# Reordered cross-attention entry, earlier closing sums, and the decay behind the value copies in a two-layer encoder trunk

**Profiler page.** The page is one execution under the profiler, slowest core; times in us unless marked ns, Lnnn a source line. Parts: engine busy times, 40 slices in busy tenths (PEclk is TensorE's granted clock), DMA queues, the critical chain, the costliest instruction groups (busy, mean ns, idle before and its releaser), DMA issues.

```text
span 3818.2 us, 54223 instructions; the slowest of 8 cores (3810.4 to 3818.2 us)
## 1 busy us (share of the span) xinstructions
PE 3647.2 (96%) x18832; PEld 1769.8 (46%) x18832; DVE 1798.3 (47%) x2716; ACT 1386.5 (36%) x2431; POOL 524.5 (14%) x696
## 2 busy tenths in 40 slices
PE   6999999999998999999989999999999989999998
PEld 2445444444554544444434444444455545444443
DVE  4554522226777653313365644223277775523225
ACT  3235410115776462010342354110267754520104
POOL 0002100000443120000111021000014431200002
PEclk9999999999999999999999999999999999999999
DMA  5326021211121511221364340121212116011212
GB/s 123 56 45 100 1 45 34 43 35 34 23 41 30 95 26 23 38 40 34 94 193 65 65 70 12 36 42 34 45 23 44 25 34 111 1 34 34 45 34 89
DMA packets 59130, 190.32 MB, mean 50 GB/s; under 512 B 2928, under 2 KB 23536, under 8 KB 42992
## 3 DMA queue, kind: packets, MB, share of 16 engines
q0 software_dynamic: 34496, 142.62, 22.0%
q1 hardware_dynamic: 24368, 44.23, 3.6%
HBM read 312.67 MB, written 16.78 MB: 86 GB/s over the span
## 4 chain that ended last, share of the span: by engine, by line
PE 81%; DVE 8%; ACT 5%; issue 4%; POOL 1%; DMA 1%; DVEq 0%; SPq 0%; ACTq 0%; POOLq 0%
PE ps L558 32%; PE ps L479 12%; PE ps L433 7%; PE ps L504 7%; PE ps L719 5%; PE ps L674 5%; PE ps L797 5%; PE ps L364 2%; PE ps L619 2%; DVE hT_sb L383 2%; DVE F_sb L853 1%; ACT L886 1%; ACT F_sb L886 1%; ACT B_sb L356 1%; PE ps L634 1%
## 5 line engine op out<-in xcount | busy, mean ns | idle before, releaser
L558 PE MATMUL ps<-hT_sb,slot 128*128 128x512 bf16 x5632 | 1218.2, 379 | 0.0
L558 PEld LDWEIGHTS ps<-hT_sb,slot 128*128 128x128 bf16 x5632 | 551.1, 98 | 664.5
L564 ACT ACTIVATE F_sb<-ps 128x512 f32<-128x512 f32 x352 | 210.3, 597 | 1410.6 <-PE ps L558 1398.0
L566 DVE TENSOR_TENSOR aT_sb<-ps,F_sb 128x512 bf16<-128x512 f32 x352 | 243.1, 692 | 944.7 <-PE ps L558 929.7
L479 PE MATMUL ps<-aT_sb,slot 128*128 128x512 bf16 x2048 | 443.3, 379 | 0.0
L433 PE MATMUL ps<-aT_sb,slot 128*128 128x512 bf16 x1792 | 400.8, 382 | 2.7 <-DVE B_sb L841 2.7
L797 PE MATMUL ps<-hT_sb,slot 128*128 128x512 bf16 x1536 | 359.7, 379 | 36.7 <-ACT F_sb L809 22.7
L1313 POOL DMA_DIRECT2D slot<-wp x140 | 82.2, 588 | 2168.4 <-PE ps L558 1218.9
L504 PE MATMUL ps<-hT_sb,slot 128*128 128x512 bf16 x1536 | 348.0, 386 | 23.2 <-DVE hT_sb L383 11.3
L479 PEld LDWEIGHTS ps<-aT_sb,slot 128*128 128x128 bf16 x2048 | 200.4, 98 | 241.6
L483 DVE TENSOR_TENSOR xT_sb<-ps,xT_sb 128x512 f32<-128x512 f32 x256 | 177.2, 692 | 264.3 <-PE ps L479 264.3
(11 more groups left out here) (122 smaller groups left out, 3358.1 us busy)
## 6 DMA issues: line engine op xcount, KB each, us to landing
slot<-wp POOLq DMA_DIRECT2D x124, 1024.0 KB, 9.1
xT_sb<-xT SPq DMA_DIRECT2D x7, 2048.0 KB, 16.8
outT<-xT_sb SPq DMA_DIRECT2D x7, 2048.0 KB, 7.4
slot<-wp POOLq DMA_DIRECT2D x16, 768.0 KB, 9.9
F_sb<-memT SPq DMA_DIRECT2D x4, 1024.0 KB, 13.0
xT_sb<-xT SPq DMA_DIRECT2D x8, 256.0 KB, 5.6
hT_sb<-xT SPq DMA_DIRECT2D x1, 2048.0 KB, 13.1
F_sb<-xT SPq DMA_DIRECT2D x1, 2048.0 KB, 22.4
```

Source lines behind the costliest of these rows:

```text
L558: P.pe(lambda e, kc=kc, pb=pb, co=co, ts=ts: e.matmul(psb[pb][:], lhsT=slot[:, kc, co:co + 128], rhs=hT[:, kc, ts], start=(kc == 0), stop= ...
L564: P.act(lambda e, pa=pa, fs=fs: e.activation(out=Fp[fs], in_=psb[pa][:], func=AF.Silu), reads=[("ps", pa)], writes=[("F", fs)])
L566: P.dve(lambda e, pbk=pbk, fs=fs, lc=lc, ts=ts: e.tensor_tensor(out=aT[:, lc, ts], in0=psb[pbk][:], in1=Fp[fs], op=ALU.mult), reads=[("ps" ...
```

**Old kernel.**

| what | value |
|---|---|
| median of 3 executions | 3819.69 us |
| profiled execution, its time | 3819.86 us |
| its span on the slowest core | 3818.2 us (cores 3810.4 to 3818.2 us) |
| TensorE matmul busy | 3647.2 us (96%) |
| VectorE busy | 1798.3 us (47%) |
| ScalarE busy | 1386.5 us (36%) |
| GpSimd busy | 524.5 us (14%) |
| chain that ended last | TensorE 81%, VectorE 8%, ScalarE 5%, issue 4% |

**Reference program.**

```python
def hgrn2_mixer(h, w_in, w_out, g_norm, lb):
    q, f, i, og = jnp.split(h @ w_in, 4, axis=-1)
    q = jax.nn.silu(q)
    g = lb + (1.0 - lb) * jax.nn.sigmoid(f)
    k = 1.0 - g
    logg = jnp.log(g)
    # scan over chunks, per head, b = cumsum(logg) inside the chunk:
    #   o = (q * exp(b)) @ state + causal(q k decay) @ i
    #   state = exp(b_last) * state + (k * exp(b_last - b))^T @ i
    o = rmsnorm(o, g_norm)                       # per head
    return (o * jax.nn.silu(og)) @ w_out

def memory_cross_attn(h, mem_n, w_q, w_kv, w_o): # mem_n = rmsnorm(mem, norm_mem)
    q = h @ w_q
    k, v = jnp.split(mem_n @ w_kv, 2, axis=-1)
    p = jax.nn.softmax(q @ k^T * X_HEAD_DIM ** -0.5)
    return (p @ v) @ w_o

def swiglu(h, w_in, w_out):
    a, b = jnp.split(h @ w_in, 2, axis=-1)
    return (jax.nn.silu(a) * b) @ w_out
```

**Patch.** Six moves; the arithmetic stays as it is.

- The memory's RMSNorm runs in earlier quarters of the output projection before it, each layer with its own quarters, and its root lies in buffer 10 in place of 9.
- In layer 1 the load of the memory is issued inside the last full period, behind the powers of the last unit, and no longer behind that period.
- The cross-attention's ring of PSUM banks is set before the last tile of the recurrence's output projection, starts at bank 3 and is not reset at the entry; the first deferred part of the last tile's norm comes between the keys and the fold.
- The copies of the folded values begin on VectorE and no longer on ScalarE.
- In a period, the decay of the state for the first chunk (`start_state`) comes behind the two value copies (`e_i`).
- In a period, the second closing sum (`sumsq(1)`) comes ahead of the second gate block (`d_f(e, 1)`).

```diff
@@ -595,11 +595,11 @@
 
     TM = [(Bp[8 + c // 2][:, (c % 2) * 256:(c % 2) * 256 + 256], ("B", 8 + c // 2)) for c in range(8)]
 
-    def mem_parts(l):
+    def mem_parts(l, at):
         mn = Norm(lambda c: memf[:, c, :], "g_mem%d" % l, MEM, lambda c: ("F", c // 2),
-                  lambda c: memn[:, c, :], lambda c: ("F", 4 + c // 4), 9, TM)
-        return {(2, 3): lambda: mn.squares(range(8)), (3, 0): lambda: mn.sums(),
-                (3, 1): lambda: mn.apply(range(4)), (3, 2): lambda: mn.apply(range(4, 8))}
+                  lambda c: memn[:, c, :], lambda c: ("F", 4 + c // 4), 10, TM)
+        return {at[0]: lambda: mn.squares(range(8)), at[1]: lambda: mn.sums(),
+                at[2]: lambda: mn.apply(range(4)), at[3]: lambda: mn.apply(range(4, 8))}
 
     def copy_out(k, out, src, scale, reads, writes):
         if k % 2 == 0:
@@ -646,17 +646,17 @@
                     psb[pb][:], lhsT=vT[:, 2 * h + dd, mc * 128:(mc + 1) * 128], rhs=slot[:, 2 * h + dd, :],
                     start=(dd == 0), stop=(dd == 1)),
                     reads=[stok, ("B", 8 + h)], writes=[("ps", pb)])
-            copy_out(j, VW[:, j, p * 512:(p + 1) * 512], psb[pb][:], 1.0, [("ps", pb)], w_tok(j))
+            copy_out(j + 1, VW[:, j, p * 512:(p + 1) * 512], psb[pb][:], 1.0, [("ps", pb)], w_tok(j))
             if j % 2 == 1:
                 yield
 
     def xa_stage(take, free, g_next):
         S_BANKS, T_BANKS, O_BANKS = [0, 1, 2, 3], [4, 5], [6, 7]
-        ps_state["ring"] = list(range(8))
         scale = 1.0 / 16.0
         for p in range(2):
             xa_chan(*take(), p, kT, lambda d0: [("F", 6 + d0 // 4)], scale, 1)
             free()
+        flush(1)
         for p in range(2):
             xa_fold(*take(), p)
             free()
@@ -733,7 +733,7 @@
                 scores(k, vw)
                 if vw is not None:
                     free()
-            if 1 <= k < 6:
+            if 1 <= k < 5:
                 ps_state["ring"] = T_BANKS
                 flush(1)
             if 2 <= k < 4:
@@ -1034,13 +1034,14 @@
                 sumsq(0)
             if m is not None:
                 powers(m)
+            if m == NU - 1:
+                xa_mem(seq)
             if d is not None:
                 d_i(d, 0)
             if b is not None:
                 close(b, 0)
             if m is not None:
                 queries(m)
-                start_state(m)
             if b is not None:
                 square(1)
             if d is not None:
@@ -1048,6 +1049,8 @@
                 logs(d)
                 d_i(d, 1)
                 e_i(d, 1)
+            if m is not None:
+                start_state(m)
             if e is not None:
                 p1 = units[e][0]
                 if p1 not in wts:
@@ -1064,14 +1067,14 @@
                 finish(b, 0)
             if d is not None:
                 scan(d, 0)
+            if b is not None:
+                sumsq(1)
             if e is not None:
                 d_f(e, 1)
             else:
                 drain(n, 1)
             if n == -1:
                 flush()
-            if b is not None:
-                sumsq(1)
             if m is not None:
                 outer(m, 0)
             if b is not None:
@@ -1133,20 +1136,18 @@
             if not tail:
                 held = (take(), take())
                 spec = lambda tt: norm_x(g_next, tt, (8, 9, 8, 10)[tt], (TH3, TH2, TH3, TB)[tt])
-                tail["out"] = OutNorm(held, 8, spec, extra=mem_parts(l))
+                tail["out"] = OutNorm(held, 8, spec, extra=mem_parts(l, ((2, 1), (2, 2), (2, 3), (3, 0))))
             tail["out"].quarter(n - NU + 2, (0, 2, 3, 5).index(pos))
 
         for n in range(-2, NU + 1):
             period(n)
             if n == NU - 2:
                 free(2)
-            if n == NU - 1:
-                xa_mem(seq)
+        ps_state["ring"], ps_state["n"] = [3, 4, 5, 6, 7, 0, 1, 2], 0
         for q in range(4):
             tail["out"].quarter(NT - 1, q)
         tail["out"].close()
         free(2)
-        ps_state["ring"] = list(range(8))
 
     steps = []
     outs = []
@@ -1288,7 +1289,7 @@
                             extra = {}
                             if conv:
                                 xa_mem(seq)
-                                extra = mem_parts(l)
+                                extra = mem_parts(l, ((1, 1), (1, 3), (2, 1), (2, 2)))
                             pair = (take(), take())
                             late = 10 if conv else 7
                             o = OutNorm(pair, nkc, lambda tt: norm_x(g, tt, (8, 9, 8, late)[tt], (TG, TB)[tt % 2]),
```

**Effect.** The kernel now needs 0.86% less time.

| | before | changed |
|---|---|---|
| median time | 3819.26 us (4 runs) | 3785.95 us (4 runs) |
| ratio, 95% interval | | 0.9914 (0.9892 to 0.9937) |
| span of the profiled execution | 3818.2 us | 3784.2 us |
| TensorE matmul busy | 3647.2 us | 3647.8 us |
| chain that ended last | TensorE 81%, VectorE 8%, issue 4% | TensorE 85%, VectorE 5%, issue 3% |

What follows compares the result with a forecast made beforehand. The prediction took TensorE, busy 96% of the span, to set the end, with only idle time to win. Its terms, 11.7 + 2 + 5 + 3 = about 21 us, less some 3 us, gave 18 us: 3802 us, range 3788 to 3815.

Steps and rivals of the forecast that it cites:

- The value copies, forecast at 5 us: Folded value product: 10.5 us of waits for ScalarE copies; with the first copy on VectorE half is taken, 5 us.
- The recurrence, forecast at 3 us: Recurrence periods: earlier copies and closing sums gain at most 15 us, mostly returning as read-out waits; 3 us counted.
- That TensorE's idle time is all there is to win: Whole kernel: TensorE is busy 96% of the span, so only its idle time can be won.
- The entry, forecast at 13.7 us: Cross-attention entry: fresh banks and earlier memory norm remove 11.7 us of waits; shorter waits at the memory sums give 2 us.
- The 3 us taken off for new waits: Whole kernel: some 3 us subtracted from the summed gains for waits that the change newly creates.
- The way to a slower kernel: Recurrence: decay beside GpSimd's product stretches VectorE's chain 0.4 us in 28 periods, entry waits move later; 11 us added, 3831 us.

**Why the prediction was wrong in size and right in kind.**

The forecast was 3802 us, 18 us faster; the kernel became 33.3 us faster, 3785.95 us.

Main cause of the 33.3 us: TensorE, which sets the end, stood idle less and ran at half its clock less at the entry and inside of the cross-attention, and the periods of the recurrence became 0.3 us shorter. Of the 34.0 us by which the span shrank, 14.4 us lie between the keys and the SwiGLU (7.6 us of idle time and 6.7 us of clock), 8.2 us in front of the keys at the start and behind the convolution, and 11.5 us in the two recurrences and the entries behind them; of these 6.9 us are shorter periods.

The step that failed most is the recurrence's: forecast at 3 us, it gave 11.5 us on top of the other moves. The value copies, forecast at 5 us, gave 9.0 us on top of the entry. These steps are differences of times, each taken against the kernel before as it ran beside it: 12.8 us for the entry alone, 21.8 us for the entry with the value copies (from a single time), 33.3 us for the whole change.

- **The recurrence, forecast at 3 us.** The prediction said that VectorE's chain sets the period, that its order changes and its work doesn't, and that TensorE's shorter waits would therefore come back as others. The waits did come back in part: 26.7 us fewer in front of the gate and query blocks, 10.8 us more in front of the later read-out, 4.7 us more in front of the state products. Wrong was that the chain keeps its length. The second decay took 0.82 us on VectorE in place of 1.13 us, since GpSimd's closing product, behind whose end it ends by 0.28 us in every kernel, now ended 0.3 us earlier. Four periods took 74.08 us in place of 75.35 us, and 28 periods 516.5 us in place of 523.4 us. That is 6.9 us and not 0.32 us x 28 = 9 us, since some periods, above all of the second sequence, gained less. Against the kernel with the entry and the copies alone, whose periods were longer, it is 8.1 us (524.6 us there); the rest of this step lies at the recurrence's end (2.9 us in the profiled executions, 1.7 us of them one slow stretch fewer).
- **That both recurrence moves share the work** was neither forecast nor expected. With the closing sum moved alone four periods took 74.07 us, with the decay moved alone 74.18 us, with both 74.08 us: either is enough. By themselves the decay made the kernel 7.6 us faster, and the sum some 5 us by five of its six times, with an interval that holds no change (ratio 0.9994, 0.9981 to 1.0007).
- **The value copies, forecast at 5 us.** The wait that the forecast halved shrank from 10.5 to 6.5 us, 4 us, as it said. It left out two things: the wait in front of the attention's output product fell as well, by 2.3 us, and the wait for the copies was cut into two pieces of at most 1.0 us. With the entry reordered the clock had fallen behind the whole wait in 28 of 32 stages (four on each of the eight cores); behind the pieces it fell in 2 of 32, and in the changed kernel in none. Alone the copies gave 7.6 us, 6.2 us of it idle time.
- **That TensorE's idle time is all there is to win** left out the clock. TensorE ran the same 3588 matrix instructions in the four stages between keys and SwiGLU in 613.76 us instead of 620.50 us. That is 6.7 us which no row of waits contains. In the kernel before, the 64 key products took 8.81 us in three entries of four and 7.15 us in one (on the eight cores they were slow in 19 of 32). With extra products in the idle time before the keys, and nothing of that time taken away, they took 7.15 us at a granted clock of 1.00 in all 32: the idle time brings the slow clock, not the keys' operands or the weights that land meanwhile.
- **The entry, forecast at 13.7 us** (11.7 us of waits for a bank and for the normalised memory, and 2 us of shorter waits), came out at 12.8 us, but that is partly luck. The listed waits went, and so did 4.0 us in front of the fold and the slow stretches behind the keys. As much was lost again: the clock now fell behind the next wait, of 2.6 us for the copies of the folded values, in all four stages where it had in one; 2.5 us of waits came at the first scores, and the recurrence's periods and its end became longer.
- **The 3 us taken off for new waits** were real: 2.5 us at the first scores in two stages, and a third slow stretch in the recurrence's last periods, where the kernel before had two (1.7 us). They are contained in the steps above.
- **The way to a slower kernel**, the decay beside GpSimd's product stretching VectorE's chain by 0.4 us a period, named the right contention, but the moved decay wasn't stretched (0.41 us, before 0.42 us), and the other one became shorter.

In sum the forecast was 18 us (its terms make 18.7 us) and the measured gain 33.3 us: 8.5 us more from the recurrence, 4 us more from the copies, 1 us less from the entry, and 3 us that were taken off and are already in the measured steps.

The Trainium skill's page "TensorE: Matmul & The Clock Gate", in "Part 1: The HAM clock gate", says that the array's clock has two levels, 1.2 and 2.4 GHz, follows how busy TensorE has lately been, and that the number of slow products at a kernel's start varies from run to run. The traces agree on the two levels and on the cause: four products take 1.03 us at a granted clock of 1.00 and 1.91 us at 0.50, and the keys were never slow once their wait was gone or filled. They show such a scatter in the midst of a kernel too: with the same waits in front of them, the keys were slow in 19 of 32 entries in one kernel and in 20 of 32, partly others, in another. Its page "SBUF — State Buffer", in "Who interferes with whom", says that a VectorE instruction with two SBUF inputs contends with a GpSimd instruction that reads SBUF, and that the later one is blocked, not slowed. The traces agree: the decay has both its inputs in SBUF and ends 0.27 to 0.28 us behind GpSimd's product, while the product in front of it, with one input in PSUM (L917), takes its 0.40 us beside GpSimd's.

What stays open: which waits the clock falls behind in a given execution is partly chance, so the 6.7 us are those of the slowest cores of these executions and not a constant. That a fall in front spares or moves the next one is seen in the counts; by what rule is not shown. Why some periods were longer with the entry reordered but the period unchanged wasn't tried, both recurrence moves together weren't timed without the others, and the end of the recurrence in the second sequence gained some 3 us less than in the first, of which one slow stretch explains 1.7 us.

**What to carry to other kernels.**

On a kernel bound by TensorE, price a wait of two to three and a half microseconds in front of it at its length plus up to 1.7 us of slow clock, and expect the slow clock to move to the next long wait until all of them are short; cutting a wait into two of 1 us can be worth more than the time that it saves. Count the slow stretches on all cores before reading a gain from one: here the slowest core had four where the average had 2.9. When an engine's chain sets a period, look at how long each of its instructions takes beside the other engines' and not only at their number: an instruction of VectorE that takes longer than its twin and always ends at the same distance behind one of GpSimd's is probably waiting for it, also where it is only 0.4 us longer. Before adding up the gains of two moves, ask whether they remove the same delay.

**What was not expected of the hardware.**

- The granted clock fell behind idle times of 1.95 to 3.5 us of TensorE, and not behind all of them: in the kernel before, 2.30 us before the keys and three of four waits of 2.6 us for the copies went by without it, while 2.40 us before the keys and the fourth wait for the copies did not. On the eight cores 16 of 16 waits of 3.5 us were followed by a fall, 3 of 16 of 2.3 to 2.4 us and 4 of 32 of 2.6 us; with the value copies alone it was 9 of 16 and 11 of 16 for the first two. Nearly each fall cost the same, 1.7 us (a mean of 0.72 over 6 us). In the second sequence of the changed kernel two falls came 14 us apart in the recurrence's last periods; its timeline:

```profile
3079.53 0.27 PE L974 MATMUL ps<-B_sb 128*128 128x128 bf16 x2 [1.95 <-DVE aT_sb L1014]
...
3079.75 5.30 PE L433 MATMUL ps<-aT_sb,slot 128*128 128x512 bf16 x16
...
3093.69 0.38 PE L961 MATMUL ps<-B_sb 128*128 128x128 bf16 x4 [2.42 <-ACT B_sb L930]
3093.91 5.30 PE L433 MATMUL ps<-aT_sb,slot 128*128 128x512 bf16 x16
```

 The same 16 products take 3.62 us elsewhere in that timeline.
- A fall was moved by neighbours: with the keys' wait gone or filled, it came some 50 us later, at a wait behind which it had come in 4 of 32 stages before: in 28 of 32 with the keys' wait gone, in 22 of 32 with it filled.
- GpSimd's closing product took 1.54 us in the changed kernel, where it began 0.58 us before the end of VectorE's scan (L853), and 1.17 us with the decay moved alone, where it began 0.21 us before it. It ended 0.96 us behind the scan in both, at the same point of the period (8.41 and 8.40 us after the gate product). In the kernel before it began 0.11 us behind the scan and ended 1.27 us behind it. That is why an earlier closing sum gains no more than the moved decay.
